# Second half of the last down matrices loaded and multiplied in two parts, final norm's weight row spread by TensorE

**Profiler page.** The page is one execution under the profiler, slowest core; times in us unless marked ns, Lnnn a source line. Parts: engine busy times, 40 slices in busy tenths (PEclk is TensorE's granted clock), DMA queues, the critical chain, the costliest instruction groups (busy, mean ns, idle before and its releaser), DMA issues.

```text
span 706.9 us, 11320 instructions
## 1 busy us (share of the span) xinstructions
PE 627.6 (89%) x4770; PEld 402.0 (57%) x4770; DVE 269.5 (38%) x608; ACT 183.2 (26%) x371; POOL 58.1 (8%) x39
## 2 busy tenths in 40 slices
PE   6999999989999999699689999997999996667774
PEld 5598999977674474274224355576566463234331
DVE  5346348752123333133132798814213231111214
ACT  4463444342110010010005358714111010000003
POOL 1222223300000000000002530000000000000000
PEclk9999999999999999899899999999899998899888
DMA  9973337989998999999997805079999999999993
GB/s 312 283 250 122 120 121 249 413 298 379 396 420 337 422 421 420 420 422 420 410 387 259 297 2 178 2 274 420 417 421 419 420 421 421 421 420 420 420 402 150
DMA packets 63423, 233.34 MB, mean 330 GB/s; under 512 B 14914, under 2 KB 15220, under 8 KB 41860
## 3 DMA queue, kind: packets, MB, share of 16 engines
q1 hardware_dynamic: 61140, 232.32, 83.3%
q10 hardware_dynamic: 2224, 0.20, 0.2%
HBM read 231.44 MB, written 1.05 MB: 329 GB/s over the span
## 4 chain that ended last, share of the span: by engine, by line
PE 66%; DMA 17%; SPq 8%; DVE 5%; ACT 2%; issue 1%; DVEq 0%; ACTq 0%
PE bank L1990 12%; PE bank L2079 6%; PE bank L2055 5%; PE bank L1651 5%; PE bank L1653 5%; PE bank L1652 5%; PE bank L2028 5%; PE bank L2042 4%; DMA ring<-in_moe_w_gate 4%; DMA tail<-in_moe_w_up 4%; DMA spare<-in_moe_w_gate 4%; DMA ring<-in_moe_w_up 4%; SPq L422 3%; SPq L425 3%; PE bank L1668 2%; PE bank L2147 2%
## 5 line engine op out<-in xcount | busy, mean ns | idle before, releaser
L1990 PE MATMUL bank<-ring,hnT 128*32 128x256 f32 (+1 forms) x1480 | 130.2, 429 | 32.4 <-DMA ring<-in_moe_w_up 13.0
L1990 PEld LDWEIGHTS bank<-ring,hnT 128*32 128x32 f32 x1480 | 64.3, 119 | 78.8 <-issue 35.6
L2079 PE MATMUL bank<-moe_scratch 128*128 128x512 f32 (+1 forms) x160 | 79.0, 617 | 3.7 <-DVE moe_scratch L1418 2.0
L1386 DVE TENSOR_TENSOR h<-bank,h 128x512 f32<-128x512 f32 (+1 forms) x80 | 55.1, 689 | 51.7 <-PE bank L2079 51.5
L2028 PE MATMUL bank<-ring,moe_scratch 128*32 128x512 f32 x404 | 58.6, 596 | 0.8 <-ACT moe_scratch L869 0.5
L2055 PE MATMUL bank<-sel,hn 128*128 128x256 f32 x240 | 59.0, 405 | 0.0
L2055 PEld LDWEIGHTS bank<-sel,hn 128*128 128x128 f32 x240 | 57.9, 336 | 0.0
L1403 DVE TENSOR_TENSOR moe_scratch<-moe_scratch,bank 128x256 f32<-128x256 f32 x16 | 6.7, 421 | 133.1 <-ACT moe_scratch L867 133.1
L1651 PE MATMUL bank<-hnT_hi,mix_hi 128*128 128x272 f32 x192 | 57.1, 298 | 0.0
L1653 PE MATMUL bank<-hnT_lo,mix_hi 128*128 128x272 f32 x192 | 55.6, 290 | 0.0
L1652 PE MATMUL bank<-hnT_hi,mix_lo 128*128 128x272 f32 x192 | 55.2, 288 | 0.0
(11 more groups left out here) (328 smaller groups left out, 922.2 us busy)
## 6 DMA issues: line engine op xcount, KB each, us to landing
ring<-in_moe_w_gate SPq DMA_DIRECT2D x45, 1024.0 KB, 25.7
ring<-in_moe_w_down SPq DMA_DIRECT2D x44, 1024.0 KB, 17.7
ring<-in_moe_w_up SPq DMA_DIRECT2D x41, 1024.0 KB, 23.5
ring<-in_sc_w_in SPq DMA_DIRECT2D x12, 1024.0 KB, 12.5
tail<-in_moe_w_up SPq DMA_DIRECT2D x7, 1024.0 KB, 24.6
ring<-in_moe_w_gate SPq DMA_DIRECT2D x26, 256.0 KB, 5.7
ring<-in_moe_w_up SPq DMA_DIRECT2D x26, 256.0 KB, 5.7
ring<-in_moe_w_down SPq DMA_DIRECT2D x13, 512.0 KB, 18.1
```

The lines of the kernel that those rows point to most:

```text
L1386: nc.vector.tensor_tensor(hh, B[[7, 4][k % 2]][0:n, :], hh, ALU.add).then_inc(sem(f"h_added{l}"), 1)
L1990: return mm(bank[at, :], xT[:, c, mine], right, start=(c == 0), stop=(c == KC - 1))
L2079: mm(B[[7, 4][k % 2]][0:m, :], selgT[:, TILE_AT[t]:TILE_AT[t] + m], y[:, half, :], start=True, stop=True).then_inc(sem(f"sc_ps{l}"), 1)
```

**Starting point.**

| what | value |
|---|---|
| median of 3 runs | 709.65 us (708.91 to 710.96) |
| the profiled execution: its own time | 708.68 us |
| the profiled execution: span in the trace | 706.9 us |
| TensorE matmuls busy | 627.6 us, 89% of the span |
| VectorE, ScalarE busy | 269.5 us, 183.2 us |
| moved by DMA | 233.34 MB, mean 330 GB/s |
| mean granted TensorE clock | 0.958 of full speed |

**Computes.**

```python
def hierarchical_moe(h, w_group, b_group, w_expert, b_expert, w_gate, w_up, w_down):
    ...
    gates = jnp.sum(jax.nn.one_hot(expert_id, N_EXPERTS, dtype=jnp.float32) * top_w[..., None], axis=1)
    out = jnp.zeros(xt.shape, jnp.float32)
    for e in range(N_EXPERTS):
        he = jax.nn.silu(xt @ w_gate[e]) * (xt @ w_up[e])
        out = out + gates[:, e:e + 1] * (he @ w_down[e]).astype(jnp.float32)
    return out.astype(h.dtype).reshape(bsz, T, D)
...
    for i in range(DEPTH):
        ...
        h = h + hierarchical_moe(rms_norm(h, norm_ffn[i]), moe_w_group[i], moe_b_group[i], moe_w_expert[i],
                                 moe_b_expert[i], moe_w_gate[i], moe_w_up[i], moe_w_down[i])
    return rms_norm(h, norm_final)
```

**Modification.** In layer 1 the second half of the last quad's down matrices is loaded as two parts of 256 columns: the middle ones of all four experts, then the last ones of all four. Each part has a product of its own, into banks 6 and 3 instead of bank 6 for both. VectorE copies the middle part and later the last one, and the spread of the second half goes by parts into banks 2 and 5, where the first half keeps 7 and 4.

The weight row of the final norm is loaded in four pieces of 256 columns, each to one partition, ahead of the layer's remaining weights. Four products with a row of ones, each waiting for the one before, spread it over banks 0 and 1; they stand on TensorE between the transposes of the last quad and its first down product. VectorE multiplies the first half of each tile by the row before the root is known (`gained`); once it is, VectorE (tile 1) and ScalarE (tile 2) multiply that half by the reciprocal root alone. The second halves keep the pass with both. The squares go to `hnT`, and the first half of tile 2 is stored on ScalarE's signal.

Besides, some semaphores are merged (`rank_ps` and `load_ps` into `ranks_ps`, `o_std` into `o_ss`, `p_rcp` into VectorE's chain). `gain_rows` lies in columns of the constants that layer 1 does not read.

```diff
@@ -178,7 +179,7 @@
         sq_part = [sel[:, :, :, :].rearrange("p a b c -> p (a b c)")[:, T * i:T * i + T] for i in range(2)]
-        gain_last = slots[RING_ORDER[1][GAIN_AT]][:, 0:D]
+        gain_rows = consts[:, 128:384]
         spent = [0]
@@ -417,9 +418,14 @@
                 elif kind == "half_d":
-                    cols = slice(half * W, half * W + W)
+                    cols = slice(half * W, half * W + (W if half == 0 or l == 0 else W // 2))
                     src = A["moe_w_down"][l, e].rearrange("(p c) n -> p c n", c=2)[:, :, cols]
                     sp.dma_start(dst.rearrange("p (c n) -> p c n", c=2)[:, :, cols], src).then_inc(sem(f"weights{l}_{stage_of(i) % NSEM}"), 16)
+                    if l and i == NU - 1:
+                        for j in range(4):
+                            end = slots[slot_of(l, NU - 4 + j)].rearrange("p (c n) -> p c n", c=2)
+                            src = A["moe_w_down"][l, 4 * (NQ - 1) + j].rearrange("(p c) n -> p c n", c=2)
+                            sp.dma_start(end[:, :, LAST_COLS], src[:, :, LAST_COLS]).then_inc(sem("last_down"), 16)
                 elif kind != "d":
@@ -545,15 +551,17 @@
             first_units1()
-            more1 = rest_of_units(1)
-            sp.wait_ge(sem("stage_done1"), more1 * NSTAGE + stage_of(last_user(1, RING_ORDER[1][GAIN_AT])) + 1)
-            sp.dma_start(gain_last, A["norm_final"].rearrange("(a n) -> a n", a=1).broadcast_to([P, D])).then_inc(sem("gain_in"), 16)
-
-            for i in range(2):
-                for half in range(2):
-                    cols = slice(half * W, half * W + W)
-                    sp.wait_ge(sem("hn_ready"), HN_BEFORE[4] + 2 * i + half + 1)
-                    sp.dma_start(out[0, i * P:(i + 1) * P, cols], hn[:, 1 + i, cols]).then_inc(sem("out_done"), 16)
+            for j in range(4):
+                sp.dma_start(gain_rows[32 * j:32 * j + 1, :], A["norm_final"].rearrange("(a n) -> a n", a=4)[j:j + 1, :]).then_inc(sem("gain_in"), 16)
+            rest_of_units(1)
+
+            for i, half in ((0, 0), (0, 1), (1, 0), (1, 1)):
+                cols = slice(half * W, half * W + W)
+                if (i, half) == (1, 0):
+                    sp.wait_ge(sem("norm_std"), upto(4) + 3)
+                else:
+                    sp.wait_ge(sem("hn_ready"), HN_BEFORE[4] + i + half + 1)
+                sp.dma_start(out[0, i * P:(i + 1) * P, cols], hn[:, 1 + i, cols]).then_inc(sem("out_done"), 16)
             sp.wait_ge(sem("out_done"), 64)
@@ -647,12 +655,15 @@
                             cols = slice(half * W, half * W + W)
-                            nc.scalar.activation(hn[:, t, cols], h[:, ROW[t], cols], ACT.Square,
+                            sq_out = hnT[:, :, :].rearrange("p c n -> p (c n)")[:, D * i + half * W:D * i + half * W + W]
+                            nc.scalar.activation(sq_out, h[:, ROW[t], cols], ACT.Square,
                                                  accum_out=(stats[:, 4, 0, t:t + 1], half_ss[:, t:t + 1])[half]).then_inc(sem("norm_ss"), 1)
                             if half:
                                 act.wait_ge(sem("norm_var"), upto(4) + i + 1)
                                 nc.scalar.activation(stats[:, 4, 2, t:t + 1], stats[:, 4, 1, t:t + 1], ACT.Sqrt,
                                                      bias=eps_bias[:, 0:1], scale=1.0 / D).then_inc(sem("norm_std"), 1)
+                    act.wait_ge(sem("norm_rcp"), 3)
+                    nc.scalar.activation(hn[:, 2, 0:W], hn[:, 2, 0:W], ACT.Copy, scale=stats[:, 4, 3, 2:3]).then_inc(sem("norm_std"), 1)
                     return
@@ -1071,21 +1082,19 @@
-                def scaled(i, half):
-                    t = NORM_TILES[4][i]
-                    cols = slice(half * W, half * W + W)
-                    nc.vector.scalar_tensor_tensor(hn[:, t, cols], h[:, ROW[t], cols], stats[:, 4, 3, t:t + 1], gain_last[:, cols],
+                def scaled(t):
+                    nc.vector.scalar_tensor_tensor(hn[:, t, W:D], h[:, ROW[t], W:D], stats[:, 4, 3, t:t + 1], B[1][:, :],
                                                    ALU.mult, ALU.mult).then_inc(sem("hn_ready"), 1)
                 total(0)
                 invert_root(4, 0)
-                dve.wait_ge(sem("gain_in"), 32)
-                scaled(0, 0)
+                nc.vector.tensor_scalar(hn[:, 1, 0:W], hn[:, 1, 0:W], stats[:, 4, 3, 1:2], None, ALU.mult).then_inc(sem("hn_ready"), 1)
                 total(1)
-                scaled(0, 1)
-                invert_root(4, 1)
-                scaled(1, 0)
-                scaled(1, 1)
+                scaled(1)
+                dve.wait_ge(sem("norm_std"), upto(4) + 2)
+                nc.vector.reciprocal(stats[:, 4, 3, 2:3], stats[:, 4, 2, 2:3]).then_inc(sem("norm_rcp"), 1)
+                dve.wait_ge(sem("norm_rcp"), 3)
+                scaled(2)
@@ -1412,6 +1421,16 @@
                                 select(8 * (q // 2 + 2), 8)
+                        if l and q == NQ - 1:
+                            dve.wait_ge(sem("middle_ps"), r + 1)
+                            nc.vector.tensor_copy(y[:, 1, 0:W // 2], B[6][:, 0:W // 2]).then_inc(sem("y_dve1"), 1)
+                            add_half(base, 0)
+                            if final:
+                                gained(base, 0)
+                            add_half(base, 1)
+                            dve.wait_ge(sem("stage_done1"), r * NSTAGE + down_stage(q, 1) + 1)
+                            nc.vector.tensor_copy(y[:, 1, W // 2:W], B[3][:, 0:W // 2]).then_inc(sem("y_dve1"), 1)
+                            continue
                         if q == NQ - 1:
@@ -1430,10 +1449,30 @@
-                def last_group(r):
-
-                    groups(r, (NQ - 1,))
-                    add_tokens(r * NQ, NQ - 1, (1,))
+                def add_half(base, k):
+
+                    i, half = k % 2, k // 2
+                    bank = B[[7, 4][i]] if half == 0 else B[[2, 5][i]]
+                    dve.wait_ge(sem("sc_ps1"), (base + NQ - 1) * nadd + k + 1)
+                    hh = h[:, ROW[tiles[i]], half * W:(half + 1) * W]
+                    nc.vector.tensor_tensor(hh, bank[:, :], hh, ALU.add).then_inc(sem("h_added1"), 1)
+
+                def gained(base, i):
+
+                    dve.wait_ge(sem("gain_ps"), 4)
+                    dve.wait_ge(sem("h_added1"), (base + NQ - 1) * nadd + i + 1)
+                    nc.vector.tensor_tensor(hn[:, tiles[i], 0:W], h[:, ROW[tiles[i]], 0:W], B[0][:, :], ALU.mult)
+
+                def last_group(r, final=False):
+
+                    groups(r, (NQ - 1,), final)
+                    if l == 0:
+                        add_tokens(r * NQ, NQ - 1, (1,))
+                    else:
+                        if final:
+                            gained(r * NQ, 1)
+                        add_half(r * NQ, 2)
+                        add_half(r * NQ, 3)
@@ -1447,7 +1486,7 @@
                         all_but_last(r + 1)
-                last_group(more)
+                last_group(more, True)
                 return more
@@ -2027,6 +2065,14 @@
                     last.then_inc(sem(f"stage_done{l}"), 1)
+
+                def narrow_down(w, cols, bank):
+
+                    for c in range(2):
+                        for j in range(4):
+                            at = slice(SLOTS * j, SLOTS * j + SLOTS)
+                            last = mm(bank[at, 0:W // 2], heT[:, c, at], w[j][:, c * D + cols.start:c * D + cols.stop], start=(c == 0), stop=(c == 1))
+                    return last
@@ -2073,7 +2119,7 @@
                         else:
-                            pe.wait_ge(sem(f"y_dve{l}"), r * NQ + q + 1)
+                            pe.wait_ge(sem(f"y_dve{l}"), r * (NQ + l) + q + 1)
                         if k >= 2:
@@ -2109,9 +2155,28 @@
                     transpose_weights(r, q)
-                    for half in range(2):
-                        down(r, q, (half,))
-                        scatter(r, q, (half,))
+                    if l == 0:
+                        for half in range(2):
+                            down(r, q, (half,))
+                            scatter(r, q, (half,))
+                        return
+                    if final:
+                        pe.wait_ge(sem("gain_in"), 80)
+                        for j in range(4):
+                            if j:
+                                pe.wait_ge(sem("gain_ps"), j)
+                            mm(B[j // 2][:, j % 2 * 256:j % 2 * 256 + 256], ones[32 * j:32 * j + 1, :], gain_rows[32 * j:32 * j + 1, :], start=True, stop=True).then_inc(sem("gain_ps"), 1)
+                    down(r, q, (0,))
+                    w = [slots[at] for at in arrived(r, down_stage(q, 1))]
+                    narrow_down(w, MIDDLE_COLS, B[6]).then_inc(sem("middle_ps"), 1)
+                    scatter(r, q, (0,))
+                    pe.wait_ge(sem("last_down"), r * 64 + 64)
```

(33 more changed lines are left out.)

**After the run.** Change in run time: +0.39%.

The changed kernel took 710.35 us, the median of 22 runs (709.21 to 713.87); the kernel before took 708.54 us (705.02 to 710.96) in 22 runs beside it. The ratio, with which all verdicts here are given, is 1.0039, 95% interval 1.0026 to 1.0052: slower by 0.39%, or 2.8 us of 708.5. The two medians alone differ by 1.8 us, 0.26%, which is the lower end of that interval.

The account below looks back on a forecast made before the run. The prediction took the DMA's last landing and TensorE's first-half spread to end almost together, so added TensorE work shows: 2.3 us later start plus 0.2 for VectorE minus 2.0 saved gives 0.5 more, 710.0 us, range 707.7 to 711.9.

Parts of the forecast that it names:

- Nothing put on TensorE ahead of the last product is hidden by the transfers: Before the last product: last down matrix lands at 695.05, TensorE's first-half spread ends at 694.93, so added TensorE work shows.
- Four waiting products cost 2.7 us: On TensorE between transposes and first-half product: four products of 256 columns, about 0.5 us each plus 0.25 per round trip.
- The first-half product behind them takes its 1.92 us, so the last product starts 2.3 us later: On TensorE: first-half product starts near 692.7, its spread ends near 697.4, and the last product starts then, not at 695.09.
- The work behind the last landing shrinks by 2.0 us, less 0.2 for VectorE's queue: After the last landing: smaller product, copy, spread and norm save 2.0 us; VectorE's early multiplication ahead of the copy adds 0.2.
- Net 0.5 us more: Whole kernel: 2.3 us later start plus 0.2 for VectorE minus 2.0 saved, less than 0.3% of the time.
- The rival, that runs of 1 KB delay the last matrices by 5 us: Last down loads: 2 MB takes twice as long, landing near 700, time 713 us; chance of slower overall 0.23.
- the clear slowdown: Whole kernel: outcome slower by more than 0.3%, chance 0.23; strongest way there was 1 KB runs, giving 713 us.
- a change within 0.3%: Whole kernel: outcome within 0.3% of the kernel before, chance 0.59.

**Why the prediction was right in its direction and short on the size.**

The kernel became 0.39% slower (interval 0.26% to 0.52%), 2.8 us of 708.5. The forecast was 710.0 us, 0.5 us more than before, and the median came out at 710.35. That the two times lie so close is in part luck: the kernel before took 708.54 us over 22 runs, 1.1 us less than the 709.65 us of the three runs known then. The main cause is of the kind that was forecast: the four products that spread the weight row stand on TensorE's path between the last transposes and the first-half product (the last quad's down product for its first 512 columns). Added alone to the kernel before, with their row loads and the merged semaphores, they cost 0.57% (interval 0.37% to 0.77%; 4.0 us); with them left out of the changed kernel, the rest of the change gains 0.19% (0.07% to 0.32%; 1.3 us). The two together make 0.38%, the measured loss. In the traces of the kernel before and the changed one, the first-half product starts 2.8 us later behind them and then runs 1.4 us longer, at a lowered clock.

- *Nothing put on TensorE ahead of the last product is hidden by the transfers.* Right. Before, the spread of the first half ended at 694.93 and the last matrix landed at 695.05. After, the last product (the down product of the last columns) started behind the spread, 3.5 us after the transfers had all but ended.
- *Four waiting products cost 2.7 us.* Nearly right: 3.1 us on the chain of waits, 0.75 us from one start to the next, with the last already slowed by the clock. The first-half product started 4.65 us after the activation of the hidden values instead of 1.87, so 2.8 us later.
- *The first-half product behind them takes its 1.92 us, so the last product starts 2.3 us later.* This step failed. The product took 3.34 us, since the granted clock behind the four products was 0.54 instead of 1.00, and the last product started 4.0 us later (10.7 us after the activation instead of 6.7). The 2.3 us were also slightly small by the forecast's own figures: a middle product of 1.0 us overfills a wait of 0.81 us by 0.2 us. In the trace the middle product took 0.86 us. With the four products run over 128 partitions instead of one, same columns and waits, the clock stayed at 1.00, the product took 1.92 us, and the kernel was level with the one before (0.9998, 0.9973 to 1.0022). The Trainium skill, "TensorE: Matmul & The Clock Gate", "Part 1: The HAM clock gate", says that the clock has a rate of 1.2 GHz beside that of 2.4 and follows how busy TensorE has been. The two rates agree with the traces: the first-half product took 1.92 us at a granted clock of 1.00, and 3.64 us at 0.50 in the run with the second halves loaded whole. How busy TensorE was does not by itself account for the fall: one-row matmuls filled 2.92 us of 3.10 us ahead of it, and with 128 rows, where the clock held, it was 2.53 us of 2.70 us. The two runs differ in the rows; why these count, no run here shows.
- *The work behind the last landing shrinks by 2.0 us, less 0.2 for VectorE's queue.* Right: from the start of the last product to the end of the span 9.9 us after, 11.8 before, so 1.9 less.
- *Net 0.5 us more.* Too small, by the clock's share above all: in the traces it is 4.0 - 1.9 = 2.1 us, and 1.4 us of that are the slower first-half product.
- *The rival, that runs of 1 KB delay the last matrices by 5 us.* Not borne out. The rate fell to about 330 GB/s, from 375 to 391 with runs of 2 KB, but the stream had all but ended (14 GB/s) 3.5 us before its last user started. With the loads whole again the ratio was 1.0019 (1.0001 to 1.0036), which overlaps that of the changed kernel, so a small cost of the pieces can't be excluded by time. With the products left out, the last product did not wait for its pieces, and only the middle one waited, for 0.63 us.

The forecast put the clear slowdown at 0.23 and a change within 0.3% at 0.59. What tipped it was a fall of the clock that no row of the kernel before could show, as that kernel has no products of one row.

What stays open is a free place for the four products. With the products moved to the head of the last quad, the kernel equalled the one before (1.0000); with them ahead of the branch on the number of rounds, which stands in front of the last quad, it was slower (1.0024). In both, the stretch from the activation to the end was 2.2 us shorter than before, but the gate product of the last quad began 9.2 us after the last product of the quad ahead of it, where it was 5.5 us before.

**What to carry to other kernels.**

Before putting a small product on an engine to relieve another, look at what that engine does until the next landing: here it had 0.12 us to spare, and the product's wait chain alone took 3.1 us. Add the clock to the price: here products with one row left the next product at little more than half speed. And an idle stretch that the profile puts down to a transfer is free only as far as the transfer is what ends it; here a branch, by the account of two runs, held TensorE for some 4.4 us of the 6.1.

**What the runs showed of the hardware.**

- **Clock and rows.** Four products of 1 x 256 with waits between, 2.92 us busy of 3.10 us, were followed by a granted clock of 0.54 to 0.58 for 3.2 us (in the changed kernel, and with the products alone added to the kernel before). The same products with 128 rows, 2.53 us busy of 2.70 us, were granted 1.00 throughout, and so was the product behind them.
- **A branch on a register held TensorE for microseconds.** The program branches on the number of rounds ahead of the last quad and passes over a loop that these inputs do not need. With the four products placed right behind the branch, TensorE idled 4.27 us ahead of them with nothing to wait for; with the products ahead of the branch, it idled 6.35 us after them, 4.05 us of it after the awaited matrices had landed. From the read of the number to the first matmul behind the branch it was 7.1 us in both. The Trainium skill, "Runtime: NRT & Kernel Launch", "Instruction fetch mechanics", says that a taken branch to code not yet fetched waits until a transfer has brought that code. The idle time without a releaser fits this; no run here separates the fetch from the rest of the branch.
